# Four VectorE operations per inverse root in place of five, and one more modulation pair on ScalarE at four seams

**Profiler page.** How to read it: one execution, slowest core, us unless ns; L and a number is a source line. 1 busy time by engine, 2 the same in 40 slices (tenths; PEclk the granted TensorE clock), 3 DMA queues, 4 the chain that set the end, 5 groups by cost and what they waited for, 6 DMA issues and landing times.

```text
span 2767.5 us, 42557 instructions
## 1 busy us (share of the span) xinstructions
PE 2644.6 (96%) x16944; PEld 2262.1 (82%) x16944; DVE 1341.9 (48%) x2100; ACT 673.6 (24%) x1213; POOL 1382.6 (50%) x616
## 2 busy tenths in 40 slices
PE   8999999999999979999999999999999999897998
PEld 7988788899878868888887688888788888776996
DVE  1762844267275456674332534453445543443237
ACT  3432213354231230001231740001320011334001
POOL 4840102475010136566555546666646656766885
PEclk9999999999999989999999999999999999998999
DMA  6543412454342246662232045442355532322444
GB/s 234 191 173 122 171 60 93 173 185 162 141 170 76 75 151 247 238 233 92 106 107 76 17 145 181 169 149 91 106 193 199 185 121 107 122 77 77 153 175 143
DMA packets 69701, 393.26 MB, mean 142 GB/s; under 512 B 20032, under 2 KB 21568, under 8 KB 23232
## 3 DMA queue, kind: packets, MB, share of 16 engines
q1 hardware_dynamic: 57424, 311.92, 32.0%
q10 hardware_dynamic: 12144, 79.44, 7.9%
HBM read 390.23 MB, written 1.10 MB: 141 GB/s over the span
## 4 chain that ended last, share of the span: by engine, by line
issue 26%; POOL 11%; POOLq 10%; PE 10%; DMA 3%; SPq 1%; DVE 1%; ACT 1%; DVEq 0%; ACTq 0%
POOL m_ws L1736 10%; POOLq L1735 7%; DMA m_ring<-in_panels 3%; PE m_bank L1893 2%; POOLq L1748 1%; SPq L1692 1%; PE m_bank L1819 1%; POOL m_ws L1754 1%; PE m_bank L1820 1%; PE m_bank L1821 1%; POOLq L1753 1%; PE m_bank L2026 1%; PE m_bank L2038 1%; PE m_bank L1989 1%; PE m_bank L1991 1%
## 5 line engine op out<-in xcount | busy, mean ns | idle before, releaser
L1819 PE MATMUL m_bank<-m_aT,m_ws 128*128 128x512 f32 (+1 forms) x1792 | 631.4, 352 | 34.4 <-DVE m_aT_low L2446 15.7
L1820 PE MATMUL m_bank<-m_aT_low,m_ws 128*128 128x512 f32 (+1 forms) x1792 | 627.7, 350 | 0.0
L1821 PE MATMUL m_bank<-m_aT,m_ws 128*128 128x512 f32 (+1 forms) x1792 | 627.5, 350 | 0.0
L1736 POOL TENSOR_TENSOR m_ws<-m_ring,m_ws 128x2048 fp32r<-128x2048 f32 x127 | 594.5, 4681 | 18.7
L354 POOL TENSOR_TENSOR m_ws<-m_ring,m_ws 128x2048 fp32r<-128x2048 f32 x56 | 260.7, 4671 | 469.2 <-ACT m_ws L876 469.2
L1893 PE MATMUL m_bank<-m_ws,m_hs 128*128 128x512 f32 x1848 | 424.1, 391 | 5.3 <-POOL m_ws L1754 2.2
L1893 PEld LDWEIGHTS m_bank<-m_ws,m_hs 128*128 128x128 f32 x1848 | 347.3, 188 | 81.4 <-issue 6.9
L1819 PEld LDWEIGHTS m_bank<-m_aT,m_ws 128*128 128x128 f32 x1792 | 345.1, 193 | 82.1 <-issue 24.5
L1820 PEld LDWEIGHTS m_bank<-m_aT_low,m_ws 128*128 128x128 f32 x1792 | 345.0, 193 | 42.5
L1821 PEld LDWEIGHTS m_bank<-m_aT,m_ws 128*128 128x128 f32 x1792 | 344.8, 192 | 42.2
L1747 POOL TENSOR_TENSOR m_small<-m_small 128x1 f32<-128x1 f32 x158 | 31.9, 202 | 547.3 <-PE m_bank L1821 367.2
(11 more groups left out here) (361 smaller groups left out, 3683.1 us busy)
## 6 DMA issues: line engine op xcount, KB each, us to landing
m_ring<-in_panels SPq DMA_DIRECT2D x286, 1024.0 KB, 4.8
m_y<-in_w_mod_t ACTq DMA_DIRECT2D x43, 1024.0 KB, 4.9
m_prob<-in_w_mod_t ACTq DMA_DIRECT2D x21, 1024.0 KB, 4.9
m_rows<-m_gg_dram ACTq DMA_DIRECT2D x6, 1024.0 KB, 4.7
m_bias<-in_rpb SPq DMA_DIRECT2D x48, 64.0 KB, 2.4
m_rows<-in_c_rows ACTq DMA_DIRECT2D x3, 1024.0 KB, 4.7
m_ring<-in_panels SPq DMA_DIRECT2D x4, 512.0 KB, 4.5
m_hT<-in_ln_rows ACTq DMA_DIRECT2D x2, 1024.0 KB, 6.6
```

The costliest lines, as they stand in the source:

```text
L1736: nc.gpsimd.tensor_tensor(ws[:, p, 1, :], ring[:, p, :], ws[:, p, 0, :].bitcast(F32), ALU.subtract)\
L1819: mm(out, w, a, start=start, stop=False)
L1820: mm(out, w, a_low, start=False, stop=False)
L1821: return mm(out, w_low, a, start=False, stop=stop)
```

**Old kernel.**

| | before |
|---|---|
| median of 3 runs | 2774.12 us (2771.62 to 2777.28) |
| the profiled execution | 2769.39 us, its span 2767.5 us |
| PE busy | 2644.6 us (96%) |
| PEld busy | 2262.1 us (82%) |
| DVE busy | 1341.9 us (48%) |
| ACT busy | 673.6 us (24%) |
| POOL busy | 1382.6 us (50%) |

**Task.**

```python
def rms_norm(x, g):
    x32 = x.astype(jnp.float32)
    y = x32 * lax.rsqrt(jnp.mean(x32 * x32, axis=-1, keepdims=True) + RMS_EPS)
    return (y * g.astype(jnp.float32)).astype(x.dtype)

def modulate(h, shift, scale):
    return h * (1 + scale) + shift

def ffn_sublayer(h, m, sub, g_pre, g_post, w1, w2):
    shift, scale, gate = mods_of(m, sub)
    y = swiglu(modulate(rms_norm(h, g_pre[sub]), shift, scale), w1, w2)
    return h + MACARON_WEIGHT * gate * rms_norm(y, g_post[sub])
```

**Modification.**

`inverse` folds the factor -0.5 of the Newton step into the operation that scales the sum, so that the add of 1.5 and the last product become one `scalar_tensor_tensor`; one operation and one drain fall away. `inverse` runs 42 times. At the seams whose sublayer before put out four tiles (four of the five seams between sublayers), VectorE no longer modulates pair 2 of the first stream (`low(e, 0, 2)`); ScalarE modulates pairs 3 and 2 there, four operations ahead of the two copies into `aT`, and its wait for VectorE's modulation is gone.

```diff
+        MODS_DVE = [(e, st, j0) for e, c in enumerate(SUBS) for st in range(c[2] // NT) for j0 in (0, 2)
+                    if j0 == 0 or st or not e or SUBS[e - 1][3] <= NT]
...
-                b = 4 * st + j0 + 1
-                for k in range(2):
-                    at = bank[:, b, k * T:(k + 1) * T]
-                    kk = 2 * (j0 + 1) + k
+                alone = (e, st, j0) not in MODS_DVE
+                for kk in range(2 * (j0 + 1), 2 * (j0 + 2)) if not alone else (2 * j0 + 2, 2 * j0 + 3, 2 * j0, 2 * j0 + 1):
+                    at = bank[:, 4 * st + kk // 2, (kk % 2) * T:(kk % 2 + 1) * T]
                     a_(at, at, ACT.Identity, scale=gsc[:, 3 * l + sub, kk, st:st + 1], bias=modv[:, l, 3 * sub, kk, st:st + 1])
                 act.drain()
                 for j in (j0 + 1, j0):
-                    if j == j0:
-                        act.wait_ge(s["op_in"], 2 * base + j0 // 2 + 1)
+                    if j == j0 and not alone:
+                        act.wait_ge(s["op_in"], mods_dve(e, st, j0))
...
-                V.tensor_scalar(t, total, 1.0 / D, 1e-6, ALU.mult, ALU.add)
+                V.tensor_scalar(t, total, -0.5 / D, -0.5e-6, ALU.mult, ALU.add)
                 V.reciprocal(r, r)
                 dve.drain()
                 V.tensor_scalar(u, r, r, t, ALU.mult, ALU.mult)
                 dve.drain()
-                V.tensor_scalar(u, u, -0.5, 1.5, ALU.mult, ALU.add)
-                dve.drain()
-                V.tensor_scalar(r, r, u, None, ALU.mult)
+                V.scalar_tensor_tensor(r, u, 1.5, r, ALU.add, ALU.mult)
                 dve.drain()
...
-                for k in (2 * j0, 2 * j0 + 1):
-                    out = bank[:, 4 * st + j0, (k % 2) * T:(k % 2 + 1) * T]
-                    last = V.tensor_scalar(out, out, gsc[:, 3 * l + sub, k, st:st + 1], modv[:, l, 3 * sub, k, st:st + 1],
-                                           ALU.mult, ALU.add)
-                last.then_inc(s["op_in"], 1)
+                if (e, st, j0) in MODS_DVE:
+                    for k in (2 * j0, 2 * j0 + 1):
+                        out = bank[:, 4 * st + j0, (k % 2) * T:(k % 2 + 1) * T]
+                        last = V.tensor_scalar(out, out, gsc[:, 3 * l + sub, k, st:st + 1], modv[:, l, 3 * sub, k, st:st + 1],
+                                               ALU.mult, ALU.add)
+                    last.then_inc(s["op_in"], 1)
```

More of the change, by code:

```diff
@@ L1676, in second_model, with mods_dve @@
         IN_F = [0, 2]
+        MODS_DVE = [(e, st, j0) for e, c in enumerate(SUBS) for st in range(c[2] // NT) for j0 in (0, 2)
+                    if j0 == 0 or st or not e or SUBS[e - 1][3] <= NT]
+        def mods_dve(e, st, j0):
+            return MODS_DVE.index((e, st, j0)) + 1
         ITEMS = [(l, i, g) for l in range(DEPTH) for i in range(4 if l < DEPTH - 1 else 2) for g in range(6)]
```

**Predicted.** TensorE, busy for 96% of the span, was taken as the bound, with gains only where it idles. Gains of 0.6 us (four-tile seams), about 0.65 (two-tile seam) and 0.46 (end), about 1.7 us, gave 2772.4 us, range 2768 to 2777.

**Outcome.** Slower: a run takes 0.87% more time than it did.

| | before | after |
|---|---|---|
| median | 2774.80 us (4 runs: the three above and one more, 2771.62 to 2777.28) | 2798.65 us (4 runs, 2796.07 to 2799.70) |
| ratio to before | | 1.0087 (95% interval 1.0075 to 1.0100) |
| the profiled execution | 2769.39 us | 2798.51 us |
| DVE busy | 1341.9 us, 2100 instructions | 1371.2 us, 2050 instructions |
| ACT busy | 673.6 us, 1213 instructions | 677.2 us, 1221 instructions |

What follows compares the result with a forecast made beforehand.

Steps and rivals of the forecast that it cites:

- the price of the dropped operation: In each inverse, the step from the dropped operation's start to the next one's start was to be saved, 0.23 us.
- Which inverses lie on the path: At each of four four-tile seams only the second tile's inverse was counted, for 0.15 us, 0.6 us in all.
- the two-tile seam: There VectorE leads the chain and ScalarE waits for its sums; three inverses in a row were to gain about 0.65 us.
- the end: At the kernel's end two inverses follow one another with no idle time; they were to gain 0.46 us.
- The modulation move: Modulation moved to ScalarE at four-tile seams: no gain; the pair's low part about 0.6 us later, unnoticed by TensorE.
- The strongest way to be slower: ScalarE's longer queue delays context tiles 2 us at each of four seams, 2780.5 us; slower by over 0.2%: chance 0.05.
- The sum of about 1.7 us: Total gain forecast from four-tile seams (0.6 us), the two-tile seam (about 0.65 us) and the end (0.46 us).

**Why the prediction was wrong.**

The forecast was 2772.4 us, with a range of 2768 to 2777 us; the change measured 2798.65 us. The main cause: the fused last operation of the inverse root reads two one-column tensors in SBUF, and when it starts while GpSimd runs an operation that splits a weight panel, it waits for that operation's end. In the trace after, 16 of its 42 instances took 0.84 to 3.92 us, together 41.8 us more than at the 0.159 us of the others, and each ended within 0.02 us of the end of a split operation. With this operation alone put into the kernel before, the ratio was 1.0087 (1.0070 to 1.0104), that of the whole change. With r given as a per-partition scalar and all else as changed, it was 0.9990 (0.9980 to 0.9999).

- **The step that failed** was the price of the dropped operation, a gain of 0.23 us in each inverse. It was read from the trace before, as the step from the start of the operation that goes to that of the next, and this took it that the fused one would cost no more than the one whose place it takes, 0.21 us. But that one had one tensor and a per-partition scalar (212 to 217 ns in all 42, 22 of which began while a split was running), the fused one two tensors. With the count left at five and only the last `tensor_scalar` replaced by a `tensor_tensor` of the same columns, the kernel before took 2796.24 us beside 2770.71.
- **The trace before held the warning.** Its other operations with two tensors in SBUF show the same spread. The subtraction for the low part of the hidden layer, and an add of two columns in the attention part:

```profile
L2496 DVE TENSOR_TENSOR m_hs<-m_hidT,m_hs x88: 409/1584/5085, 1260.9 to 2743.5; 128x512 fp32r<-128x512 f32 x66, 128x256 fp32r<-128x256 f32 x22
```

```profile
L2613 DVE TENSOR_TENSOR m_small<-m_small x18: 147/154/1134, 1526.4 to 2506.1; 128x2 f32<-128x2 f32 x18
```

  Two columns between 147 and 1134 ns can't be the operation's own time; the longest of them ended within 0.02 us of the end of a GpSimd operation. And at a seam (the stretch between two sublayers) GpSimd was busy for 5.39 of the 5.7 us from the first transposes to TensorE's start, so waits for it were to be expected.
- **Which inverses lie on the path** was judged for short inverses, and the waits changed it. At a four-tile seam only the second tile's was counted, for 0.15 us. In the trace after, three in a row on VectorE took 3.57, 1.43 and 3.90 us, for the first tile, the second tile and a tile of the context, and each held up TensorE. Its waits there grew from 1.29, 0.22 and 3.30 us to 2.94, 1.11 and 5.28 us, 4.52 us of idle time in all. Another 0.88 us came because the second tile's transposes fell into a stretch at a granted clock of 0.50, the lower of the two levels (1.2 of 2.4 GHz), after idle times of 2.94 and 1.11 us with 1.09 us of work between them. So a gain of 0.15 us became a loss of 5.4 us, four times. At the two-tile seam, where three in a row were counted for a gain of 0.65 us, TensorE's wait grew by 3.82 us. At the end, where GpSimd is idle, the two fused operations took 0.16 us each, and 0.55 us was gained where 0.46 was counted.
- **The modulation move** was forecast to bring nothing, and no effect of it could be measured: alone it gave a ratio of 1.0006 (0.9997 to 1.0016). The low part of the moved pair ended 0.64 us later relative to TensorE's start (2.83 us behind it, before 2.19), where 0.6 us was estimated, and TensorE did not wait for it.
- **The strongest way to be slower** was put on the wrong engine: ScalarE's longer queue was to make TensorE wait 2 us more for the context's tiles at each of four seams, for 2780.5 us (2772.4 and four times 2 make 2780.4). With the move alone the kernel took 2772.68 us beside 2770.71 before.
- **The sum of about 1.7 us** of gain is not contradicted by the variant without the second tensor: it took 2767.07 us beside 2770.71, and the interval of the ratio (0.9980 to 0.9999 of 2770.71 us) is a gain of 0.3 to 5.5 us, too wide to confirm the sum. How much of that belongs to the four operations alone, without the move, was not measured.

**What to carry to other kernels.**

An operation saved on VectorE was no gain here, because the one that was left reads two tensors from SBUF while GpSimd works on SBUF too. That it is only one column wide didn't help: it waited until GpSimd's operation ended, up to 4.52 us. Give a one-column factor as a per-partition scalar (here `tensor_scalar(r, u, 1.5, r, add, mult)`), which does the same arithmetic in the same number of operations and did not wait in any of 42 instances, 16 of which began while a split was running. Before fusing, look at the minimum and the maximum of one instruction in the trace for operations with the same kinds of operands; a mean or a single instance hides this.

**What the runs showed of the hardware.**

- A VectorE operation on one column with two SBUF tensors takes 0.16 us by itself and up to 4.52 us (`tensor_tensor`) or 3.92 us (`scalar_tensor_tensor`) when it starts while GpSimd splits a panel, whose longer operation ran 4.5 to 4.6 us at those places. The wait appears as the instruction's own busy time.
- Two sorts of operands did not wait. Per-partition scalars in SBUF: 212 to 216 ns in all 42 with one tensor and one scalar, 272 to 276 ns in all 42 with one tensor and two scalars; 16 and 17 of these began while a split was running. One of the two tensors in PSUM: the wide `scalar_tensor_tensor` of `branch` took 1292 to 1295 ns in all 20 in the trace before, where 10 of them began while a split was running. Its line there, and one instance with the split in which it began:

```profile
L2420 DVE SCALAR_TENSOR_TENSOR m_bank<-m_bank,m_small,m_rows x20: 1292/1293/1295, 1375.1 to 2761.9; 128x1024 f32<-128x1024 f32 x20
```

```profile
2542.62 4.51 POOL L1736 TENSOR_TENSOR m_ws<-m_ring,m_ws 128x2048 fp32r<-128x2048 f32 x1
...
2542.88 1.29 DVE L2420 SCALAR_TENSOR_TENSOR m_bank<-m_bank,m_small,m_rows 128x1024 f32<-128x1024 f32 x1
```

- GpSimd's shorter `tensor_scalar` split (1.90 us) held VectorE's operation up as its `tensor_tensor` did: 5 of the 16 long instances of the trace after ended with it, the one of 1.43 us among them.
